# Keeping the split in-projection weights in the second pass only

## What was changed

`_use` counts the uses of a tile, 0 in the first pass. `_at` is the use at which its halves are stored; up to it the tile is split, after it the halves are loaded. Before, six of the twelve tiles (those with an even number in `KEPT`) were stored in the first pass and the other six in the second. Now all twelve are stored in the second.

```diff
     if _uses > 1 and _src not in KEPT:
         KEPT[_src] = len(KEPT)
-    _at = KEPT[_src] % 2 if _uses > 2 else 0
+    _at = 1 if _uses > 2 else 0
     W_SPLIT.append(sum(n >= 0 for n in W_SPLIT) if _use <= _at else -1)
     W_KEPT.append(KEPT[_src] if _uses > 1 and _use == _at else -1)
     W_LOAD.append(-1 if _use <= _at else KEPT[_src])
```

## The program it belongs to

```python
h = rmsnorm(x, norm_mix_g[l])
u = jnp.einsum('btd,dc->btc', h, w_in[l]).astype(f32)     # D = 1024
a_gate, a_x, b_z, b_xbc, b_dt, c_qkv, c_z, c_beta, c_a, d_u = _split_cols(u)
```

## The kernel as it stood

| | |
|---|---|
| median of 3 runs | 1456.27 us (1453.2 to 1460.46) |
| the profiled execution's own time | 1458.57 us |
| its span, slowest core | 1456.8 us (cores 1431.2 to 1456.8) |
| TensorE busy | 1190.0 us, 82% |
| VectorE busy | 882.2 us, 61% |
| ScalarE busy | 568.3 us, 39% |
| HBM read, written | 145.37 MB, 31.57 MB |
| raw weight loads, 512 KB | 136 |
| loads of kept halves, 512 KB | 84 |
| stores of kept halves, 512 KB | 24 |

### One profiled run, no edit

The page is one execution under the profiler, slowest core; times in us unless marked ns, Lnnn a source line. Parts: engine busy times, 40 slices in busy tenths (PEclk is TensorE's granted clock), DMA queues, the critical chain, the costliest instruction groups (busy, mean ns, idle before and its releaser), DMA issues.

```text
span 1456.8 us, 27725 instructions; the slowest of 8 cores (1431.2 to 1456.8 us)
## 1 busy us (share of the span) xinstructions
PE 1190.0 (82%) x10655; PEld 1029.5 (71%) x10655; DVE 882.2 (61%) x2041; ACT 568.3 (39%) x984; POOL 238.5 (16%) x694
## 2 busy tenths in 40 slices
PE   4647599789898799987888869777877989999994
PEld 3645477568685577766878757676766858999993
DVE  5666476556674566755858535666643636666665
ACT  4441551351513515236154144516142435444442
POOL 3610206003232023230220400212200000000000
PEclk9868699889999799997979875677888989999997
DMA  6582533623234242424412250212146404555552
GB/s 188 192 242 80 172 104 122 181 80 139 85 120 146 87 145 74 122 79 166 172 62 98 70 148 27 78 52 51 53 129 205 147 1 131 174 176 173 174 173 91
DMA packets 82212, 178.74 MB, mean 123 GB/s; under 512 B 12144, under 2 KB 42256, under 8 KB 81696
## 3 DMA queue, kind: packets, MB, share of 16 engines
q1 hardware_dynamic: 81440, 176.41, 38.2%
q10 hardware_dynamic: 640, 0.56, 0.1%
HBM read 145.37 MB, written 31.57 MB: 121 GB/s over the span
## 4 chain that ended last, share of the span: by engine, by line
PE 37%; DVE 20%; issue 13%; DMA 10%; ACT 8%; DVEq 6%; POOLq 2%; ACTq 1%; POOL 1%; SPq 0%
PE banks L440 7%; DMA raw_sb<-w 6%; PE banks L441 6%; PE banks L442 6%; PE banks L1721 5%; DVE wlo_sb L1016 5%; ACT whi_sb L847 4%; DVE uc_sb L1109 3%; DMA ldb_sb<-x_t 2%; PE banks L1874 1%; DVE rstd_sb L1162 1%; DVEq L1091 1%; PE banks L1483 1%; PE banks L1824 1%; PE banks L1758 1%
## 5 line engine op out<-in xcount | busy, mean ns | idle before, releaser
L440 PE MATMUL banks<-hh_sb,whi_sb 128*128 128x272 f32 (+3 forms) x1136 | 408.3, 359 | 74.3 <-DVE wlo_sb L1016 31.9
L441 PE MATMUL banks<-hh_sb,wlo_sb 128*128 128x272 f32 (+3 forms) x1136 | 380.7, 335 | 0.0
L442 PE MATMUL banks<-hl_sb,whi_sb 128*128 128x272 f32 (+3 forms) x1136 | 380.3, 335 | 0.0
L440 PEld LDWEIGHTS banks<-hh_sb,whi_sb 128*128 128x128 f32 x1136 | 235.0, 207 | 104.0 <-issue 38.8
L442 PEld LDWEIGHTS banks<-hl_sb,whi_sb 128*128 128x128 f32 x1136 | 235.8, 208 | 14.3
L441 PEld LDWEIGHTS banks<-hh_sb,wlo_sb 128*128 128x128 f32 x1136 | 236.8, 208 | 9.4
L1016 DVE TENSOR_TENSOR wlo_sb<-raw_sb,whi_sb 128x1024 fp32r<-128x1024 f32 x136 | 166.5, 1226 | 109.4 <-ACT whi_sb L847 108.3
L847 ACT ACTIVATE whi_sb<-raw_sb 128x1024 fp32r<-128x1024 f32 x136 | 142.6, 1051 | 89.7 <-DMA raw_sb<-w 75.4
L924 ACT ACTIVATE uc_sb<-uc_sb 128x512 f32<-128x512 f32 (+2 forms) x44 | 23.6, 537 | 186.3 <-DVE uc_sb L1109 155.6
L1109 DVE SCALAR_TENSOR_TENSOR uc_sb<-ust_sb,par_sb,uc_sb 128x512 f32<-128x512 f32 (+1 forms) x120 | 83.3, 694 | 21.0 <-ACT uc_sb L910 13.3
L910 ACT ACTIVATE uc_sb<-ust_sb,par_sb 128x512 f32<-128x512 f32 (+1 forms) x40 | 30.4, 760 | 74.2 <-DVEq L1091 69.1
(11 more groups left out here) (486 smaller groups left out, 2319.7 us busy)
## 6 DMA issues: line engine op xcount, KB each, us to landing
raw_sb<-w SPq DMA_DIRECT2D x136, 512.0 KB, 3.7
whi_sb<-kept_dram SPq DMA_DIRECT2D x42, 512.0 KB, 5.1
wlo_sb<-kept_dram SPq DMA_DIRECT2D x42, 512.0 KB, 6.3
uc_dram<-uc_sb SPq DMA_DIRECT2D x36, 256.0 KB, 2.3
in_p_sb<-uc_dram SPq DMA_DIRECT2D x14, 512.0 KB, 5.4
kept_dram<-whi_sb SPq DMA_DIRECT2D x12, 512.0 KB, 5.4
kept_dram<-wlo_sb SPq DMA_DIRECT2D x12, 512.0 KB, 6.2
ldb_sb<-x_t SPq DMA_DIRECT2D x24, 256.0 KB, 4.2
```

What stands on the lines that cost most here:

```text
L440: eng.matmul(out, xh, yh, start=first, stop=False)
L441: eng.matmul(out, xl, yh, start=False, stop=False)
L442: return eng.matmul(out, xh, yl, start=False, stop=last)
```

## Timing with the edit

Change in run time: +0.96%.

The kernel took 1474.15 us (median of 12 runs, 1458.42 to 1494.34) against 1459.29 us before (12 runs in the same comparison): ratio 1.0096, 95% interval 1.0059 to 1.0133, so 14.0 us slower by the ratio (0.0096 x 1459.29). The profiled execution took 1467.35 us, with spans of 1440.4 to 1465.6 us.

What follows compares the result with a forecast made beforehand. The prediction saw no single engine full in the first two passes, the chain hopping between engines and transfers. It summed -4 - 2 + 4.7 to about -1.3 us, hence 1455 us, between 1446 and 1465 in 8 cases of 10.

Steps and rivals of the forecast that it cites:

- I count nothing for them: Second pass: transfers grow by about 3 MB at a DMA share of 0.37, with 14 us between tiles to hide in; 0 us.
- The splits, +4.7 us: Second pass: six more tiles split, 7.4 us on VectorE, taken at its 64% busy share; costs about 4.7 us.
- The first pass, -4 and -2 us: First pass: six stores go away; 4 us gained of a 5.97 us store wait, 2 more from faster tile loads.
- The faster tile loads: First pass: prompt tiles for the second pass queue behind the store traffic; their faster loads gain 2 us.
- The strongest way to the other side: Splits cost full 7.4 us, late raw loads 3 us, first pass gives only 2 us: 1465 us; slower by over 0.5%: 0.22.

## Review

### Why the prediction missed the size and the sign of the loss

The prediction was 1455 us, between 1446 and 1465, most likely no difference. The kernel took 1474.15 us, 14.0 us more than before (ratio 1.0096). Its sum was -4 and -2 us for the first pass, +4.7 us for the added splits, and nothing for the second pass's transfers.

**The step that failed: "I count nothing for them", of the second pass's transfers.** The prediction looked at bytes and at the DMA engines' share, 0.37, and found room. The main cause of the loss is the order in which SyncE issues. With every tile split, the request for the raw tile four uses ahead waits for the split made in the same section, and that split stands behind ScalarE's mixer work. The loads went out 4.5 us later (167.6 against 163.1 us, median of the cores in the trace) and, right behind a raw load and two stores, landed, the first of them, 9.3 us after their issue in place of 5.4. The product of the weight tile that follows them was moved out of PSUM 11.0 us late, and that of the pass's last tile 14.5 us late. Adding that one wait to the kernel before, with no split and no byte added, made both 8.7 us late and the kernel slower by a ratio of 1.0045. Asking for raw tiles three uses ahead, in place of four, in the second pass of the changed kernel took 8.0 of its 14.5 us away and brought the ratio from 1.0096 to 1.0020; the median core still took 7.1 us more than before. The Trainium skill says the same of who waits, in "DMA: Bandwidth & Descriptors", section "Anatomy of one DMA — SWDGE (gpsimd) path": DMA engines do not wait on semaphores, the issuing sequencer does before it dispatches. Here it is SyncE's queue, and the trace agrees: SyncE issued nothing between 156.4 and 166.4 us on core 4 of the changed kernel.

**The splits, +4.7 us: right in size, not in how.** The prediction took VectorE's busy share, 64%, of 7.4 us. With the six added splits cut to 64 of 1024 columns, 5.5 of the 14.5 us in the trace went away. But only 2.0 us of it lies at the mixer's input loads. The rest lies at the end of the pass: there a full split on VectorE lengthened TensorE's wait from 0.7 to 2.0 us, and the granted clock then halved (1.2 GHz in place of 2.4), so that the 48 matmuls behind it took 9.8 us against 6.7 on core 4. A busy share holds nothing of that; that the size fits is luck.

**The first pass, -4 and -2 us: almost nothing came.** At the second pass's norm the changed kernel was 0.4 us ahead. The 5.97 us wait for a store did go from the chain of waits. But GpSimd's set-up ended when it had ended before (its last long piece began at 64.79 us against 65.08 on core 4), and the next convolution waited for the set-up's results on VectorE: the gain of 2.7 us at the first pass's seventh tile was gone at the eighth. The prediction named that set-up and took off only a third for it. The faster tile loads were to give 2 us more. The first of them did land faster, 4.5 us after its issue in place of 5.9 (median of the cores). But it stood in SyncE's order behind a raw request that now waited for the split after the one of before, and went out at 84.7 us in place of 77.8, so the work on the second pass's first prompt tile began 3.0 us later, and three such loads (11.5 us) stood on the slowest core's chain in place of two (9.6 us). It is the same order of issue as at the mixer's loads, read from the traces alone: no run changes it by itself. With six stores left in the first pass and all the new splits added, the norm was 4.6 us later still than in the changed kernel.

**The strongest way to the other side** had splits that cost 7.4 us, raw loads 3 us late, and a small gain in the first pass, in all 1465 us. It looked at weights that come late to TensorE. What the traces show is that the weights' requests made something else late.

### What to carry to other kernels

When a change makes a buffer's refill wait for later work, look up what else the same engine issues behind that wait: in-order issue turns a harmless wait for one stream into a delay of all the others, and the transfers that were held back then go out together. The sum of bytes and the DMA share (0.37) didn't show it; the issuing engine's own queue did, as 10 us of nothing before the request and seven transfers in a burst after it. How far ahead requests go should then be counted in buffers actually free, not in uses: in the second pass of the changed kernel, with two raw buffers, three ahead was better than four.

### What the runs showed of the hardware that was not expected

- Loads that went out right behind a raw load and two stores (1.5 MB) had their first landing 9.3 to 9.9 us after the issue in four kernels, in place of 5.4 to 5.6 us in two where they went out first (difference of the cores' medians), at an unchanged size. Single cores scatter: 3.8 to 7.8 us before, 7.4 to 11.2 us after.
- A wait of TensorE that grew from 0.7 to 2.0 us, by one full split on VectorE, came with a halved clock right behind it on all eight cores of three kernels; 48 matmuls took 3.1 to 4.7 us longer. With the split at 64 of 1024 columns the wait was 0.9 us and the clock held on six of the eight cores at these matmuls. TensorE's program is the same in all of them.
